# Where a residual is scaled, and how the last norm's second tile is finished

## The edit

The eight scales on GpSimd and their semaphore go. The first addition to each piece after a norm multiplies the piece by ALPHA and adds the PSUM bank in one operation; the later additions stay as they are. For the second tile of the last norm, ScalarE's centring passes and GpSimd's offsets go; DVE subtracts the mean and multiplies by the gain in one operation, and multiplies by the reciprocal root and adds the offset in a second. Two of the first kind are placed ahead of the refinement of the root.

```diff
@@ -223,7 +223,6 @@
         hid_ready = sem("hid_ready")
         b_hi = sem("b_hi")
         b_ready = sem("b_ready")
-        y_scaled = sem("y_scaled")
         kidx_var = sem("kidx_var")
         kidx_seed = sem("kidx_seed")
         kidx_ready = sem("kidx_ready")
@@ -421,19 +420,12 @@
                 for dst, src in ((ln_g, g), (ln_b, b)):
                     nc.gpsimd.dma_start(dst, src[layer:layer + 1, :].broadcast_to([P, D])).then_inc(ln_landed, 16)
 
-            def scale_y(e, t):
-                pool.wait_ge(xt_ps, x_count(e, t, LOADS - 1))
-                nc.gpsimd.tensor_scalar(y[:, t, :], y[:, t, :], ALPHA, 1.0, ALU.mult, ALU.mult).then_inc(y_scaled, 1)
             def add_offset(n, t, j, done):
 
                 pool.wait_ge(gained, norm_count(n, t, j))
                 cols = slice(j * COLS, (j + 1) * COLS)
                 nc.gpsimd.tensor_tensor(y[:, t, cols], y[:, t, cols], ln_b[:, cols], ALU.add).then_inc(done, 1)
 
-            for t in range(TT):
-                scale_y(0, t)
             for layer in range(DEPTH):
                 pool.wait_ge(mix_ready, TT * G * (layer + 1))
                 load_ln(layer, ln1_g, ln1_b)
@@ -441,7 +433,6 @@
                 for t in range(TT):
                     for j in range(LOADS):
                         add_offset(2 * layer, t, j, x_ready)
-                    scale_y(2 * layer + 1, t)
                 pool.wait_ge(x_ready, norm_count(2 * layer, TT - 1, LOADS - 1))
                 load_ln(layer, ln2_g, ln2_b)
                 pool.wait_ge(ln_landed, 64 * layer + 64)
@@ -449,10 +440,8 @@
                     for j in range(LOADS):
                         if layer + 1 < DEPTH:
                             add_offset(2 * layer + 1, t, j, x_ready)
-                        elif t == 0 or j % 2 == 0:
+                        elif t == 0:
                             add_offset(2 * layer + 1, t, j, out_ready[t][j])
-                    if layer + 1 < DEPTH:
-                        scale_y(2 * layer + 2, t)
 
 
         @block.tensor
@@ -986,8 +975,6 @@
                 mlp(layer)
             n = 2 * DEPTH - 1
             norm_seed(n, 1)
-            for j in range(LOADS):
-                centre(n, 1, j)
 
 
         @block.vector
@@ -1050,10 +1037,16 @@
                                 act_b[:, 0:HC, 0, t * P:(t + 1) * P].bitcast(F32), ALU.subtract).then_inc(b_ready, 1)
 
             def add_to_y(c, n, t, with_stats):
+                first = c % NC < MLP0 + Q_CHUNKS
                 b = BANKS[c][t]
                 full(c, b)
                 piece = y[:, t, n * COLS:(n + 1) * COLS]
-                V.tensor_tensor(piece, piece, pw[:, b, :], ALU.add).then_inc(bank_free[b], 1)
+                if first:
+
+                    V.scalar_tensor_tensor(out=piece, in0=piece, scalar=ALPHA, in1=pw[:, b, :], op0=ALU.mult, op1=ALU.add) \
+                        .then_inc(bank_free[b], 1)
+                else:
+                    V.tensor_tensor(piece, piece, pw[:, b, :], ALU.add).then_inc(bank_free[b], 1)
                 if with_stats:
                     dve.wait_ge(bank_free[b], USES[c][b] + 1)
                     did(V.bn_stats(stats[:, t, n, :], piece))
@@ -1094,10 +1087,18 @@
                 dve.wait_ge(centred, norm_count(n, t, j))
                 V.tensor_tensor(y[:, t, cols], y[:, t, cols], ln_g[:, cols], ALU.mult).then_inc(gained, 1)
 
+            def last_gain(n, t, j):
+
+                cols = slice(j * COLS, (j + 1) * COLS)
+                dve.wait_ge(var_ready, TT * n + t + 1)
+                V.scalar_tensor_tensor(out=y[:, t, cols], in0=y[:, t, cols], scalar=mv[:, t, 0:1], in1=ln_g[:, cols],
+                                       op0=ALU.subtract, op1=ALU.mult).then_inc(gained, 1)
+
             def last_offset(n, t, j):
                 cols = slice(j * COLS, (j + 1) * COLS)
                 dve.wait_ge(gained, norm_count(n, t, j))
-                V.tensor_tensor(y[:, t, cols], y[:, t, cols], ln_b[:, cols], ALU.add).then_inc(out_ready[t][j], 1)
+                V.scalar_tensor_tensor(out=y[:, t, cols], in0=y[:, t, cols], scalar=rstd[:, t:t + 1], in1=ln_b[:, cols],
+                                       op0=ALU.mult, op1=ALU.add).then_inc(out_ready[t][j], 1)
 
 
             def lambda_sums(layer):
@@ -1354,9 +1355,6 @@
                                 for t in range(TT):
                                     take_values(c - 1, t)
                             else:
-                                if lc - 1 == OUT0:
-                                    dve.wait_ge(y_scaled, TT * (2 * layer + 1))
                                 for t in range(TT):
                                     add_to_y(c - 1, lc - 1 - OUT0, t, True)
                         if (lc, u) == (IKW + 1, 5):
@@ -1424,8 +1422,6 @@
                             take_hidden(c - 1)
                         elif u == AHEAD - 1:
                             n = j % Q_CHUNKS - 1 - UPS if j % Q_CHUNKS else N_OUT - 1
-                            if j == UPS + 1:
-                                dve.wait_ge(y_scaled, TT * (2 * layer + 2))
                             for t in range(TT):
                                 add_to_y(c - 1, n, t, j > (QUARTERS - 1) * Q_CHUNKS + UPS)
 
@@ -1443,11 +1439,13 @@
             n = 2 * DEPTH - 1
             add_to_y(ALL - 1, N_OUT - 1, 1, True)
             aggregate(1)
+            last_gain(n, 1, 0)
+            last_gain(n, 1, 1)
             scales(n, 1)
             for j in range(LOADS):
-                gain(n, 1, j)
-                if j % 2 == 1:
-                    last_offset(n, 1, j)
+                last_offset(n, 1, j)
+                if j + 2 < LOADS:
+                    last_gain(n, 1, j + 2)
 
 
 # ---- launch: one core; inputs and outputs as the reference has them ----
```

## The computation

```python
DEPTH = 2
ALPHA = (2 * DEPTH) ** 0.25

def layer_norm(x, g, b):
    xf = x.astype(jnp.float32)
    mu = jnp.mean(xf, -1, keepdims=True)
    var = jnp.mean(jnp.square(xf - mu), -1, keepdims=True)
    y = (xf - mu) * lax.rsqrt(var + LN_EPS) * g.astype(jnp.float32) + b.astype(jnp.float32)
    return y.astype(x.dtype)

for l in range(DEPTH):
    ...
    m = hybrid_mixer(x, w_in[l], w_out[l], ...)
    x = layer_norm(ALPHA * x + m, ln1_g[l], ln1_b[l])
    hdn = jnp.square(jax.nn.relu(x @ w_up[l]))
    x = layer_norm(ALPHA * x + hdn @ w_down[l], ln2_g[l], ln2_b[l])
return x
```

## The kernel as it stood

| What | Value |
|---|---|
| Time, median of 3 runs (lowest to highest) | 2463.78 us (2461.43 to 2467.45) |
| The profiled execution's own time | 2460.8 us |
| Its span in the trace | 2458.9 us |
| TensorE busy | 2430.1 us, 99% |
| DVE busy | 1495.2 us, 61% |
| ScalarE busy | 1113.8 us, 45% |
| GpSimd busy | 86.3 us, 4% |
| Scale of a tile on GpSimd (line 427), 8 times | median 2101 ns |
| Offset of a piece on GpSimd (line 433), 30 times | median 1712 ns |

### Its profile

One profiled execution on the slowest core, in us unless ns is written; L12 is line 12 of the kernel. 1 busy time (PEld: TensorE's weight loads), 2 busy tenths in 40 slices (PEclk: granted clock), 3 DMA queues, 4 the chain that ended last, 5 costly groups with the idle time before them and its releaser, 6 DMA issues.

```text
span 2458.9 us, 30025 instructions
## 1 busy us (share of the span) xinstructions
PE 2430.1 (99%) x12620; PEld 2066.5 (84%) x12620; DVE 1495.2 (61%) x1966; ACT 1113.8 (45%) x1489; POOL 86.3 (4%) x94
## 2 busy tenths in 40 slices
PE   9999999999999999999999999999999999999997
PEld 8888888878888888888878888888788888888886
DVE  5576666676556556556665766665765555655566
ACT  4445444444345344344444444543453443443443
POOL 3000000030000000000110000000300000000001
PEclk9999999999999999999999999999999999999999
DMA  9545555655665555655555545546555565555553
GB/s 304 171 164 179 170 169 169 229 176 184 214 197 189 189 188 192 199 190 187 175 170 174 172 163 168 169 169 239 171 189 193 184 201 193 188 189 191 193 195 107
DMA packets 229654, 457.94 MB, mean 186 GB/s; under 512 B 7408, under 2 KB 12272, under 8 KB 228368
## 3 DMA queue, kind: packets, MB, share of 16 engines
q1 hardware_dynamic: 227904, 444.89, 54.7%
q0 software_dynamic: 1616, 11.14, 1.2%
HBM read 452.33 MB, written 3.67 MB: 185 GB/s over the span
## 4 chain that ended last, share of the span: by engine, by line
PE 93%; DVE 4%; ACT 2%; issue 0%; DMA 0%; ACTq 0%; DVEq 0%
PE pw L477 33%; PE pw L481 16%; PE pw L496 14%; PE pw L498 14%; PE pw L497 14%; DVE w_lo L1003 1%; PE pa L553 1%; DVE y L1095 1%; PE pa L629 1%; ACT y L876 1%; PE pa L550 1%; DVE act_a L1064 0%; ACT w_hi L768 0%; PE pa L637 0%; DVE act_b L1003 0%
## 5 line engine op out<-in xcount | busy, mean ns | idle before, releaser
L1003 DVE TENSOR_TENSOR w_lo<-raw,w_hi 128x1024 fp32r<-128x1024 f32 (+1 forms) x820 | 987.5, 1221 | 679.8 <-ACT w_hi L768 671.9
L768 ACT ACTIVATE w_hi<-raw 128x1024 fp32r<-128x1024 f32 (+1 forms) x820 | 847.5, 1046 | 996.0 <-PE pw L498 522.0
L477 PE MATMUL pw<-act_a,w_hi 128*128 128x512 f32 x3456 | 1089.2, 396 | 0.0
L481 PEld LDWEIGHTS pw<-act_a,w_lo 128*128 128x128 f32 x3456 | 649.2, 188 | 153.2
L481 PE MATMUL pw<-act_a,w_lo 128*128 128x256 f32 x3456 | 679.1, 278 | 0.0
L477 PEld LDWEIGHTS pw<-act_a,w_hi 128*128 128x128 f32 x3456 | 528.1, 189 | 1.7
L496 PE MATMUL pw<-w_hi,act_b 128*128 128x512 f32 x1216 | 474.3, 390 | 0.1
L498 PE MATMUL pw<-w_hi,act_b 128*128 128x512 f32 x1216 | 473.2, 389 | 0.0
L497 PE MATMUL pw<-w_lo,act_b 128*128 128x512 f32 x1216 | 473.1, 389 | 0.0
L498 PEld LDWEIGHTS pw<-w_hi,act_b 128*128 128x128 f32 x1216 | 228.2, 188 | 47.7
L496 PEld LDWEIGHTS pw<-w_hi,act_b 128*128 128x128 f32 x1216 | 228.2, 188 | 47.5 <-DVE act_b L1253 0.9
(11 more groups left out here) (151 smaller groups left out, 1101.5 us busy)
## 6 DMA issues: line engine op xcount, KB each, us to landing
raw<-in_w_up_dram SPq DMA_DIRECT2D x128, 1024.0 KB, 5.3
raw<-in_w_down_dram SPq DMA_DIRECT2D x128, 1024.0 KB, 5.1
raw<-in_w_in_dram SPq DMA_DIRECT2D x124, 1024.0 KB, 5.0
raw<-in_w_out_dram SPq DMA_DIRECT2D x32, 1024.0 KB, 5.1
raw<-in_w_in_dram SPq DMA_DIRECT2D x8, 512.0 KB, 10.7
work<-in_ln_g_dram POOLq DMA_DIRECT2D x4, 1024.0 KB, 4.9
work<-in_ln_b_dram POOLq DMA_DIRECT2D x4, 1024.0 KB, 7.5
raw<-in_w_in_dram SPq DMA_DIRECT2D x8, 288.0 KB, 3.2
```

Of the source, the lines that this page charges most:

```text
L477: nc.tensor.matmul(pw[:, b, :], hi[:, i, cols], act_a[:, k].rearrange("p a t -> p (a t)"), start=(k == 0), stop=False)
L481: last = nc.tensor.matmul(pw[:, b, SEQ:2 * SEQ], lo[:, i, cols], act_a[:, k, 0, :], start=False, stop=(k == KT - 1))
L768: nc.scalar.activation(unit_hi(c, u), raw[:, PAIR * u:PAIR * (u + 1), 0:WIDTH[c]], ACT.Copy) \
L1003: V.tensor_tensor(unit_lo(c, u), raw[:, PAIR * u:PAIR * (u + 1), 0:WIDTH[c]], unit_hi(c, u).bitcast(F32), ALU.subtract).then_inc(lo_ready, 1)
```

## On the chip

About level: a run takes 0.19% less time than it did.

After the change the kernel takes 2457.57 us (median of 13 runs, 2456.74 to 2460.92), against 2462.21 us for the kernel before in the same rounds (13 runs, 2461.10 to 2467.45). The ratio is 0.9981, 95% interval 0.9974 to 0.9988: 4.6 us less, by the interval 3.0 to 6.4 us. The profiled execution took 2459.1 us, its span is 2457.2 us; only two of the 13 took longer.

The account below looks back on a forecast made before the run. The prediction took TensorE to bound nearly the whole span. Gains of 1.5 us at the end and 0.5 us from TensorE's wait made 2.0 us off 2463.78 us, giving 2461.8 us, range 2458.5 to 2465.5.

Parts of the forecast that it names:

- the base: The whole kernel's time before the change, 2463.78 us, from which the expected gain was subtracted.
- The multiply inside the addition: In 32 of DVE's 80 additions: scaling costs nothing, 682 ns for a scaled sum against 687 ns plain.
- TensorE's wait for the hidden rows: Where the MLPs open: 0.8 us, twice, looked removable; 0.5 us of the 1.6 us was counted as gain.
- The end: Last tile's chain on DVE: last piece done at 2454.48 instead of 2455.96 us, 1.5 us earlier.
- The last store: After the last tile's final piece: the store was to follow unchanged.
- The way to the other side: Last tile: 1.63 us per DVE piece is the operation's own; eight take 13.0 us, kernel 2469.3 us; no separate chance given.

## Looking back

### Why the prediction was too high

The kernel takes 2457.57 us; 2461.8 us were forecast, no lower than 2458.5. The direction was right and so were both places, but both terms were too small and the base was high.

**The main cause of the gain** is that DVE no longer works beside GpSimd at places where the end or TensorE waits for DVE (3.0 us: 2.0 where the MLPs open, 1.0 at the end), and then that at the very end it no longer waits for ScalarE, neither for the first estimate of the root nor for the centring (1.3 us). Measured by stretches of the trace, the end is 2.28 us shorter (18.89 to 16.61 us), and the two stretches in which an MLP opens are 0.95 and 1.04 us shorter (715.8 to 714.8 us each); the boundary between the layers is unchanged (504.1 us).

**The multiply inside the addition** was said to cost nothing. It costs nothing: 686 ns with it, 687 without.

**TensorE's wait for the hidden rows**, which DVE makes and TensorE turns where an MLP opens, is the step that failed. Contention with GpSimd's scale was named as what might come back there, but only 0.5 us was counted, of the 1.6 us that the two waits show. They went whole, and the two stretches shortened by 2.0 us together, four times the term. With GpSimd's scale merely held back until the hidden rows were through, and nothing else changed, the stretches fell by the same 0.97 us each and the kernel took 2459.55 us against 2462.05; so the scale's place was the cause, and not the fused addition or the waits that left DVE's queue. The trace before already showed it: beside the scale, which ran from 533.21 to 535.12 us, one remainder of 1024 columns took 2.38 us and its like 1.23. From that remainder to the end of the hidden rows at 539.25 us DVE had no wait, so its 1.15 us more pushed them back: with the scale held back they came 1.0 us earlier, measured from the first norm. TensorE lacked them for 0.79 us. The stretch fell by more than that row, 1.0 us and not 0.8, because the row counts from the end of the last product's record. That product began at 538.19 us; products begin 0.23 us apart here while each record lasts 0.39, so the turning was due at 538.42 us and began 0.94 us later. The Trainium skill, GPSIMD Engine Reference, section Key points, says that GpSimd shares its SBUF interfaces with VectorE and that VectorE's instructions with two SBUF inputs contend with it. The trace agrees: the remainder, with two inputs in SBUF, was stretched to 2.38 us. The operation ahead of it, with one input in PSUM, ran beside the same scale and kept its 0.68 us.

**The end** was priced at 1.5 us and brought 2.28. The chain was right: two gains in the wait for ScalarE's first estimate of the root, the refinement of the root behind them, then six operations, and no idle time. Its size was wrong: each operation was taken at its duration of 0.75 us, but in this chain the next one begins 0.66 us after the one before began; over eight operations that is 0.7 us. The last store, taken as unchanged, came 0.14 us shorter, which is little more than the 0.1 us to which the spans are given. The Trainium skill, Perfetto Trace Analysis, section Optimizing Scalar/DVE Operations, says that part of a profiled latency overlaps with the next instruction; the trace agrees, 0.74 us long and 0.66 us apart.

**The way to the other side**, that the 1.63 us of DVE's last offsets belonged to the operation on these buffers and not to GpSimd's work beside it, is refuted: with both of GpSimd's late offsets moved to DVE and the centring kept, the same offset took 0.68 us. That change alone shortened the end by 0.96 us, with two operations more on DVE. The other 1.3 of the 2.3 us, taken by subtraction, go with ScalarE's centring and with the two gains in the wait for its first estimate of the root.

**The base** was 2463.78 us, the median of three runs; the kernel before has 2462.21 us in 13 runs and 2462.05 in 33. That is 1.6 us of the 4.2 by which the forecast missed, and it is scatter of three runs, not mechanism. The two terms make 2.3 more (1.5 us for the wait, 0.8 for the end); 0.4 us are left, which is within the scatter.

### What to carry to other kernels

An operation on an engine that is almost idle can lengthen work on the busy one: look in the timeline for instructions that last about twice as long as their like, ask what GpSimd did beside them, and then whether anything waits behind them. Of the eight scales two stood ahead of rows that TensorE needed, and moving these two in time was worth as much as removing all eight; the two at the layers' boundary cost nothing, and those at the start cannot be told from its scatter. In a chain on one engine add up distances from start to start and not durations, and with an effect of a few us compare stretches between marks, since the start of the kernel scatters by as much.

### What the runs showed of the hardware

A DVE operation with a scalar per partition and two inputs in SBUF, 512 columns, takes 0.74 us and is followed after 0.66; a plain sum of that size takes 0.68 and is followed after 0.60. The fused form thus costs 0.06 us more, and two of them on a piece would still be 0.5 us shorter than three plain ones (1.32 against 1.80 us, an estimate from these distances).

The start can cost TensorE more than its wait. Stretches of 4 us of the kernel after (length, then busy us of TensorE, weight loads, DVE, ScalarE and GpSimd with their instructions, then granted clock, DMA share, GB/s):

```profile
44.00:48.00 4.00, 2.98 (x27) 2.83 (x26) 0.68 (x1) 1.77 (x2) 0.00 (x0) 1.00 1.04 398
48.00:52.00 4.00, 3.40 (x13) 2.92 (x14) 3.90 (x9) 2.24 (x3) 0.00 (x0) 0.70 1.06 385
```

and of the kernel before:

```profile
44.00:48.00 4.00, 4.00 (x37) 3.96 (x37) 1.88 (x2) 2.01 (x2) 0.00 (x0) 1.00 1.05 399
48.00:52.00 4.00, 4.00 (x25) 3.51 (x24) 3.90 (x9) 3.17 (x4) 0.00 (x0) 1.00 1.05 387
```

In the execution after TensorE sat idle for 1.0 us and then 0.6 us of these stretches, in one wait of 1.6 us, and its granted clock was 0.70 on average in the second, between its two levels of 1.2 and 2.4 GHz; taken us by us, it was 0.50, the lower level, from 50 to 52 us. Before, TensorE was busy throughout both stretches at 1.00. The weights that it then needs were on their way at some 390 GB/s in both. The clock also fell in the kernel before with its last tile's offsets moved to DVE (0.67, behind a wait of 1.3 us). It stayed at 1.00 in the kernel after with the old end put back, behind a wait of 1.2 us, and in the kernel before with only the new end, behind one of 2.2 us, so the length of the wait alone does not decide it.

The wait is for the remainder of a weight unit, and ScalarE's rounding ahead of it waits for the unit's transfer. DVE's timeline has that remainder, first in the kernel before and then in the kernel after:

```profile
46.12 2.36 DVE L1003 TENSOR_TENSOR w_lo<-raw,w_hi 128x1024 fp32r<-128x1024 f32 x2 [2.62 <-ACT w_hi L768]
...
47.32 2.36 DVE L990 TENSOR_TENSOR w_lo<-raw,w_hi 128x1024 fp32r<-128x1024 f32 x2 [4.73 <-ACT w_hi L757]
```

The first product on this unit begins between 47.72 us (before) and 49.68 us (the kernel before with only the new end). From there to the first norm's first offset it is 456.5 to 456.6 us in the four traces whose clock stayed at 1.00, and 458.2 us in the two in which it fell: the fall cost 1.6 us. These two together, the moment of that product and the clock, make up the scatter of the start in the six traces: of the 2.5 us between before and after, 0.9 and 1.6. Neither goes by the scales on GpSimd: with them the product began at 47.72, 48.58, 48.76 and 49.68 us, without them at 47.92 and 48.60, and the clock fell once in each group. What delays the transfer, and why the clock fell in these two traces, stays open.
